# A one-step decoder trunk on one core: value and score products of sample attention issued in another order

## Chip, core and metric

The kernel runs on one core of a Trainium2 chip. The metric is the device time of one execution in microseconds (us), less being better.

## What is computed

One layer of a decoder trunk is applied to a prompt of 1024 tokens and to eight samples of four new tokens each, which have 1024 past tokens in a paged cache. The layer has a combined input projection, three mixers (native sparse attention, a gated linear recurrence, gated linear attention), merge gates, an output projection and an MLP. The change touches the sparse attention of the eight samples alone. Cut to what matters, the reference computes for each sample

```
q = pr['nsa_q'].reshape(DB, S, NSA_KV_HEADS, NSA_HPG, NSA_HEAD_DIM)
...
s_s = jnp.einsum('btghd,bgtkld->bghtkl', q, k_g) * scale + bias_s
p_s = _masked_softmax(s_s..., ...)
o_s = jnp.einsum('bghtkl,bgtkld->btghd', p_s.astype(v_g.dtype), v_g)
o_w = _nsa_window(q, pos_q, kv_w[:, :, 0], kv_w[:, :, 1], pos_k, rel_bias)
...
o = g[:, :, 0] * o_c + g[:, :, 1] * o_s + g[:, :, 2] * o_w
```

that is, scores against 32 compressed keys, 1024 + 4 selected keys and 512 + 4 window keys, a softmax for each of the three, and the probabilities times the values. With 8 heads and 4 new tokens a sample has 32 query rows.

## The kernel before

The kernel runs stage after stage; each is a block in which every engine has its own list of instructions and the engines meet at semaphores. The stages are front (norm, compressed keys), project_nsa, sample_attention, prompt_attention, lru, then gla, merge, output and MLP, and the final norm. All engines meet at the end of a block, so prompt_attention begins when sample_attention has ended on all of them.

**sample_attention** (L965) handles the samples in two halves (`hf`) of four (`u`); sample `b = 4*hf + u`. Its 32 query rows are columns of a matrix `qbd[:, b, :]` (128 x 32), which is the stationary operand of all score products, and the sample's results lie in the 32 PSUM partitions `r = 32u ... 32u+31`. So each half fills all 128 partitions, and each sample of a half uses 32 columns of TensorE's array of its own (a strip of columns, below). All these operands are float32; every product shows in the trace as two matmul instructions, called passes here, each with its weight load.

Per half, TensorE (PE) does the following in this order, and the numbers are the lines of the kernel before:

- For each sample, three groups `q` of four transposes of key pages into PSUM (L1064), each followed by four matmuls of another job (`fill`, L297, the merge gates' projection, float16, 24 matmuls to a chunk). Before a group it waits until ScalarE has copied an earlier group out of the PSUM bank (`kcopy`, L1062). Before a sample's first group it waits for its nine key loads (`key_in`, L1058).
- Then that sample's scores: compressed keys (L1074), new selected and new window keys (L1076, L1077), and three products of 512 keys each (L1080), each after the ScalarE copy of its keys (L1079).
- After four samples the gates (L1083), a chunk of fill, the importance sums (L1087), another chunk, the compressed values (L1095, four samples one after the other, 32 x 32 weights), the transposes of the probabilities (L1107), a chunk of fill.
- Then, after waits for all value loads of the half (L1113, L1114), the value products (L1116 to L1122): sample by sample, for the selected branch (`z = 0`) eight tiles of 128 keys and the four new keys, for the window branch (`z = 1`) four tiles and the four new keys. The tiles have 128 weight rows, the new keys have 4. The last one signals `o`.
- Half 0 then does one more chunk of fill, and both transpose the combined output (L1127).

**ScalarE** (ACT) copies each group of transposed keys into `kT` (L1146), which has two buffers, `b % 2`; from sample 2 on it waits until the scores that read the buffer are done (`score`, L1145). Between the copies of one sample and the next it issues, from its own queue, the window keys and three of the eight key pages of sample `b + 3` (L962, L956 in `other_keys`), and every second sample it evacuates a chunk of fill (L309). A new chunk of fill on PE waits for that evacuation.

**SyncE** (SP) issues the other five key pages of sample `b + 3` after the transposes of sample `b`, and two value pages of each sample. **GpSimd** (POOL) issues the other six value pages and the window values of each sample (L1010, L1047). The value tiles have one buffer a sample of a half, so POOL and SP issue the loads of half 1 only after `o` of half 0 (L1045, L1029).

**VectorE** (DVE) waits for the scores of a half (L1206), makes the softmaxes, and after `o` combines the three branches (L1253 to L1256).

Of the kernel before, what the change touches and what calls it, by code (L numbers as in the profile page):

```python
# [16 lines left out]
P = 128  # L17
D = 1024
KD = D // P
SEQ = 1024  # L20
NB = 8
NS = 4
# [9 lines left out]
NCB = SEQ // CB  # L32
# [932 lines left out]
def sample_attention(k, fill):  # L965


    nc, d = k.nc, k.d
    HS = 4
# [5 lines left out]
    s = {n: k.sem("sa_" + n) for n in names}  # L975
# [3 lines left out]
    with ExitStack() as es:  # L979
# [3 lines left out]
        kT = spare[:, 3072:3072 + 3072].rearrange("p (u n) -> p u n", u=2)  # L983
        vals = sb("vals", [P, HS, 12, P])
# [3 lines left out]
        PT = spare2[:, 1632:1632 + 14 * P].rearrange("p (j n) -> p j n", j=14)  # L988
        comb = spare2[:, 3500:3628]
        qbd, bias = sb("qbd", [P, NB, 32]), sb("bias", [P, 132])  # L990
# [61 lines left out]
        @block.tensor  # L1052
        def _(pe):
            pe.wait_ge(s["q"], 2)
            for hf in range(2):
                for u in range(HS):
                    b = hf * HS + u
                    pe.wait_ge(key_in[b % 3], 16 * 9 * (b // 3 + 1))  # L1058
                    for q in range(3):
                        n = 3 * b + q  # L1060
                        if n >= 2:
                            pe.wait_ge(s["kcopy"], n - 1)  # L1062
                        for j in range(4):
                            ins = nc.tensor.transpose(k.ps[:, BT + n % 2, j * P:(j + 1) * P], sample_keys(k, b)[:, 4 * q + j, :],  # L1064
                                                      k.c('ident'))
                        ins.then_inc(s["kturn"], 1)
                        fill.multiply(pe, PIECE)
                    if hf and u == 0:
                        pe.wait_ge(s["sprep"], 2 * hf)
                        pe.wait_ge(s["wprep"], 1)  # L1070
                        pe.wait_ge(s["cprep"], 2 * hf)
                        pe.wait_ge(s["fac"], 1)
                    r = slice(32 * u, 32 * u + 32)
                    nc.tensor.matmul(k.ps[r, BX, XC:XC + NCB], qbd[:, b, :], k.kcT[:, b, :], start=True, stop=True)  # L1074
                    new = slice(SEQ + b * NS, SEQ + (b + 1) * NS)
                    nc.tensor.matmul(k.ps[r, BX, XSN:XSN + NS], qbd[:, b, :], k.kT[:, 0, new], start=True, stop=True)  # L1076
                    nc.tensor.matmul(k.ps[r, BX, XWN:XWN + NS], qbd[:, b, :], k.kT[:, 1, new], start=True, stop=True)  # L1077
                    for q in range(3):
                        pe.wait_ge(s["kcopy"], 3 * b + q + 1)  # L1079
                        ins = nc.tensor.matmul(k.ps[r, BS + q if q < 2 else BW, :], qbd[:, b, :], kT[:, b % 2, q * 512:(q + 1) * 512],  # L1080
                                               start=True, stop=True)
                    ins.then_inc(s["score"], 1)
                nc.tensor.matmul(k.ps[:, BX, XG:XG + 24], k.c('tokrow', TS)[:, hf * P:(hf + 1) * P], k.gN[0:TS, NT, :],  # L1083
                                 start=True, stop=True).then_inc(s["gate"], 1)
                fill.multiply(pe, CHUNK)
                pe.wait_ge(s["csoft"], hf + 1)
                nc.tensor.matmul(k.ps[:, BX, XI:XI + NCB], k.c('headsum'), Cs, start=True, stop=True).then_inc(s["imp"], 1)  # L1087
                nc.tensor.transpose(k.ps[0:NCB, BO, 3 * P:], Cs, k.c('ident')).then_inc(s["cturn"], 1)
                fill.multiply(pe, CHUNK)
                pe.wait_ge(s["ccopy"], hf + 1)  # L1090
                if hf:
                    pe.wait_ge(s["comb"], 1)
                for u in range(HS):
                    b = hf * HS + u
                    nc.tensor.matmul(k.ps[32 * u:32 * u + 32, BO, 0:P], PTc[:, 32 * u:32 * u + 32], k.vcN[:, b, :],  # L1095
                                     start=True, stop=True)

                pe.wait_ge(s["kcopy"], 3 * (hf * HS + HS))
                for q in range(4):
                    pe.wait_ge(s["exp"], 3 * hf + (2 if q < 2 else 3))  # L1100
                    n = 4 * hf + q
                    if n >= 2:
                        pe.wait_ge(s["pcopy"], n - 1)
                    if q < 3:
                        for j in range(4):
                            src = Ss[:, (4 * q + j) * P:(4 * q + j + 1) * P] if q < 2 else Ws[:, j * P:(j + 1) * P]
                            ins = nc.tensor.transpose(k.ps[:, BT + q % 2, j * P:(j + 1) * P], src, k.c('ident'))  # L1107
                    else:
                        nc.tensor.transpose(k.ps[0:NS, BT + 1, 0:P], Ss[:, PAST:NK], k.c('ident'))
                        ins = nc.tensor.transpose(k.ps[0:NS, BT + 1, P:2 * P], Ws[:, WIN:WIN + NS], k.c('ident'))  # L1110
                    ins.then_inc(s["pturn"], 1)
                fill.multiply(pe, CHUNK)
                pe.wait_ge(val_in[hf], 16 * (9 - VA) * HS)  # L1113
                pe.wait_ge(val_sync[hf], 16 * VA * HS)  # L1114
                pe.wait_ge(s["pcopy"], 4 * hf + 4)
                for u in range(HS):  # L1116
                    b, r = hf * HS + u, slice(32 * u, 32 * u + 32)
                    for z, tiles in ((0, range(0, 8)), (1, range(8, 12))):
                        out = k.ps[r, BO, (z + 1) * P:(z + 2) * P]
                        for j in tiles:  # L1120
                            nc.tensor.matmul(out, PT[:, j, r], vals[:, u, j, :], start=(j == tiles[0]), stop=False)
                        ins = nc.tensor.matmul(out, PT[0:NS, 12 + z, r], k.vS[:, b, z, :], start=False, stop=True)  # L1122
                ins.then_inc(s["o"], 1)
                if not hf:
                    fill.multiply(pe, CHUNK)
                pe.wait_ge(s["comb"], hf + 1)
                nc.tensor.transpose(k.ps[:, BO, 3 * P:], comb, k.c('ident')).then_inc(s["oturn"], 1)  # L1127

        @block.scalar
        def _(act):  # L1130
# [4 lines left out]
            for hf in range(2):  # L1135
                for b in range(hf * HS, hf * HS + HS):
# [5 lines left out]
                    for q in range(3):  # L1142
                        act.wait_ge(s["kturn"], 3 * b + q + 1)
                        if b >= 2:
                            act.wait_ge(s["score"], b - 1)  # L1145
                        nc.scalar.copy(kT[:, b % 2, q * 512:(q + 1) * 512], k.ps[:, BT + (3 * b + q) % 2, :]).then_inc(s["kcopy"], 1)  # L1146
                    if b + 3 < NB:
                        other_keys(b + 3)
# [24 lines left out]
        def _(dve):  # L1173
# [29 lines left out]
            for hf in range(2):  # L1203
                if hf:
                    fill.split_lo(dve, 3)
                dve.wait_ge(s["score"], HS * (hf + 1))  # L1206
                dve.wait_ge(s["gate"], hf + 1)
                nc.vector.tensor_copy(xs[:, XG:XG + 24], k.ps[:, BX, XG:XG + 24])
                done(nc.vector.tensor_copy(xs[:, 0:40], k.ps[:, BX, 0:40]))
# [2081 lines left out]
```

## Time and profile before

| | us |
|---|---|
| median of 3 runs | 2123.66 |
| lowest and highest run | 2119.49, 2127.45 |
| span of the profiled execution | 2110.7 |
| TensorE busy in it | 1984.5 (94%) |
| mean granted TensorE clock in it | 0.984 |

The span runs from the first to the last instruction of one profiled execution. That execution has no separate device time in what was shown; the time of a run has some 9 to 17 us around the span, by the lowest and the highest run. Times in the rows below count from the span's start. L numbers are lines of the kernel; PEld are weight loads, which overlap the matmuls. The length of a row of the timeline reaches from the first start to the last end of the instructions merged in it, and the modelled end of a matmul overlaps the next one; paces are therefore read from start to start.

### The profile page before, as it was taken

The numbers are of one execution on the slowest core, as the hardware profiler recorded it, in microseconds if no ns is written. First come the engines' busy times: TensorE is split into PE (matmuls) and PEld (weight loads), VectorE is DVE, ScalarE is ACT, GpSimd is POOL, SyncE is SP. The second block draws the span as 40 slices with busy tenths as digits, with TensorE's granted clock in tenths as the row PEclk, the third lists the DMA queues.
The fourth block names the chain that finished last, engine by engine and source line by source line (L and its number), as shares of the span: only waits on it lengthen the run. The fifth ranks groups of instructions, "written<-read, shape, count | busy, mean of one in ns | idle before, by whom it ended". The sixth has DMA issues, their size and how long they took to land. (4 is left out here: it accounts for less than half of the span.)

```text
span 2110.7 us, 39418 instructions
## 1 busy us (share of the span) xinstructions
PE 1984.5 (94%) x15573; PEld 1405.0 (67%) x15573; DVE 1220.5 (58%) x2384; ACT 824.0 (39%) x1539; POOL 147.1 (7%) x168
## 2 busy tenths in 40 slices
PE   6899889699999998999999999999999999999998
PEld 5786545466666666556666666666786686687687
DVE  5331142588888885645242555576674674685585
ACT  4322232266666664363332333333322422422332
POOL 2300033400000000002001211000000000000000
PEclk9999999799999999999999999999999999999998
DMA  8702453111111102202202085201122122122112
GB/s 230 197 27 80 166 152 112 45 42 42 42 42 42 42 32 62 67 21 87 61 25 76 15 265 177 80 21 31 48 54 61 31 61 71 31 61 61 41 41 83
DMA packets 199906, 154.21 MB, mean 73 GB/s; under 512 B 10321, under 2 KB 185590, under 8 KB 199674
## 3 DMA queue, kind: packets, MB, share of 16 engines
q1 hardware_dynamic: 190522, 139.00, 22.2%
q0 software_dynamic: 4416, 10.57, 1.8%
q8 instruction: 118, 1.93, 0.4%
q10 hardware_dynamic: 4800, 2.30, 0.4%
q14 instruction: 50, 0.41, 0.1%
HBM read 124.66 MB, written 31.33 MB: 74 GB/s over the span
## 5 line engine op out<-in xcount | busy, mean ns | idle before, releaser
L225 PE MATMUL ps<-hH,wH 128*128 128x352 f16 x816 | 167.7, 315 | 3.9 <-DVE wL L175 2.5
L225 PE MATMUL ps<-hH,wL 128*128 128x352 f16 x816 | 167.5, 314 | 0.0
L225 PE MATMUL ps<-hL,wH 128*128 128x352 f16 x816 | 167.1, 314 | 0.0
L297 PE MATMUL ps<-hH,wH 128*128 128x352 f16 x480 | 151.7, 316 | 8.0 <-ACT cmpT L309 7.8
L2757 PE MATMUL ps<-arena,wH 128*128 128x264 f16 x1024 | 157.0, 276 | 1.5 <-DVE wL L2895 1.5
L297 PE MATMUL ps<-hL,wH 128*128 128x352 f16 x480 | 151.5, 316 | 0.0
L297 PE MATMUL ps<-hH,wL 128*128 128x352 f16 x480 | 151.3, 315 | 0.0
L2736 PE MATMUL ps<-hH,wH 128*128 128x352 f16 x720 | 146.6, 313 | 1.7 <-DVE wL L2889 1.7
L2736 PE MATMUL ps<-hL,wH 128*128 128x352 f16 x720 | 146.6, 313 | 0.0
L2736 PE MATMUL ps<-hH,wL 128*128 128x352 f16 x720 | 146.6, 313 | 0.0
L1441 DVE SCALAR_TENSOR_TENSOR oL<-ps,oL 128x512 f16<-128x512 f32 (+7 forms) x256 | 111.5, 456 | 50.6 <-ACT oL L1433 50.0
L204 DVE SCALAR_TENSOR_TENSOR wL<-w,wH 128x1024 f16<-128x1024 f32 x28 | 34.5, 1232 | 183.4 <-ACT wH L197 183.4
L2916 DVE TENSOR_TENSOR arena<-arena 128x1056 f32<-128x1056 f32 x32 | 40.3, 1258 | 153.0 <-ACT arena L2823 153.0
L1475 ACT ACTIVATE oL<-ps,pastat 128x640 f32<-128x640 f32 (+9 forms) x192 | 107.1, 558 | 49.6 <-DVE pastat L1512 42.7
L225 PEld LDWEIGHTS ps<-hH,wH 128*128 128x128 f16 x816 | 79.9, 99 | 48.9 <-issue 4.2
L2757 PEld LDWEIGHTS ps<-arena,wH 128*128 128x128 f16 x1024 | 99.9, 98 | 17.5 <-DVE wL L2895 2.6
L1433 ACT ACTIVATE oL<-ps 128x512 f16<-128x512 f32 (+7 forms) x256 | 98.2, 410 | 33.1 <-PE ps L1384 31.1
L1384 PE MATMUL ps<-cst,oL 128*128 128x128 f32 (+7 forms) x592 | 102.3, 283 | 7.1 <-DVE oL L1441 7.1
L225 PEld LDWEIGHTS ps<-hH,wL 128*128 128x128 f16 x816 | 80.2, 98 | 42.5
L225 PEld LDWEIGHTS ps<-hL,wH 128*128 128x128 f16 x816 | 80.1, 98 | 42.6
L1512 DVE TENSOR_REDUCE pastat<-ps 128x1 f32<-128x640 f32 (+9 forms) x192 | 101.8, 530 | 6.6
L2348 PE MATMUL ps<-oH,arena 128*128 128x352 f16 x576 | 102.5, 313 | 0.4 <-DVE arena L2368 0.4
(466 smaller groups left out, 4113.6 us busy)
## 6 DMA issues: line engine op xcount, KB each, us to landing
w<-in_mlp_w SPq DMA_DIRECT2D x64, 512.0 KB, 4.1
w<-in_w_in SPq DMA_DIRECT2D x36, 512.0 KB, 4.6
hH<-gates SPq DMA_DIRECT2D x24, 528.0 KB, 3.9
gates<-cmpT SPq DMA_DIRECT2D x20, 528.0 KB, 3.0
paw<-in_w_in SPq DMA_DIRECT2D x16, 512.0 KB, 4.6
hL<-in_w_branch SPq DMA_DIRECT2D x24, 256.0 KB, 4.0
arena<-xTd SPq DMA_DIRECT2D x8, 528.0 KB, 7.6
fxn<-in_x_prompt SPq DMA_DIRECT2D x8, 512.0 KB, 5.3
```

Of the source, the lines that this page charges most:

```text
L204: self.k.nc.vector.scalar_tensor_tensor(self.k.wL[:, slot % 2, :, :], self.k.w32[:, slot, :, :], WS, self.k.wH[:, slot % 2, :, :], ALU.mul ...
L225: ins = nc.tensor.matmul(k.ps[:, 3 * parity + c, 0:CH], w[:, kt, :], x[:, kt, c * CH:(c + 1) * CH], start=(kt == 0 and x is inH and w is w ...
L297: ins = k.nc.tensor.matmul(k.ps[:, self.bank, 0:CH], w[:, i % 2, kt, :], x[:, kt, c * CH:(c + 1) * CH], start=(m == 0), stop=(m == 3 * KD ...
L1384: ins = nc.tensor.transpose(k.ps[0:n, 4 + bank, u * P:(u + 1) * P], prob[:, j % 3, (a + u) * P:(a + u) * P + n], k.c('ident'))
L1433: nc.scalar.activation(probH[0:n, j % 3, a:a + len(tiles), :].rearrange("p u n -> p (u n)"), k.ps[0:n, 4 + bank, 0:w], ACT.Copy, scale=PS) ...
L1441: nc.vector.scalar_tensor_tensor(at[0], k.ps[0:n, 4 + bank, 0:len(tiles) * P], PS, at[1], ALU.mult, ALU.subtract).then_inc(low_out[bank], 1)
L1475: nc.scalar.activation(prob[:, j % 3, 0:width(j)], scores(j), ACT.Exp, bias=stat[:, NEG, j % 12:j % 12 + 1], accum_out=stat[:, SUM, j % 12 ...
L1512: ins = nc.vector.tensor_reduce(neg, sc, AX, ALU.max, negate=True)
L2348: ins = nc.tensor.matmul(k.ps[:, 3 * s + c, 0:CH], w[:, s, kt, :], x[:, 4 * z + kt, c * CH:(c + 1) * CH], start=(kt == 0 and w is wH and x ...
L2736: ins = nc.tensor.matmul(k.ps[:, 3 * p + c, 0:CH], w[:, p, kt, :], x[:, kt, c * CH:(c + 1) * CH], start=(kt == 0 and w is k.wH and x is k. ...
L2757: ins = nc.tensor.matmul(k.ps[:, 2 * (r % 4) + c, 0:N], w[:, r % 4, kt, :], x[:, c * N:(c + 1) * N], start=(kt == 0 and w is wH and part = ...
L2916: tt(sq[:, i % 3, :], sq[:, i % 3, :], sq[:, i % 3, :], ALU.mult).then_inc(sq_made, 1)
```

## The change

The value products of a half are issued key tile by key tile, with the four samples innermost: for each branch and each tile (the four new keys being the last) samples 0 to 3 follow each other. The score products are issued for two samples at a time: after the transposes of an even sample nothing is scored, and after those of the odd one the products of the two samples alternate. The `score` semaphore counts pairs, and the two waits on it are changed to match.

```diff
--- before.py
+++ after.py
@@ -1065,20 +1065,26 @@
                                                       k.c('ident'))
                         ins.then_inc(s["kturn"], 1)
                         fill.multiply(pe, PIECE)
-                    if hf and u == 0:
+                    if u % 2 == 0:
+                        continue
+                    if hf and u == 1:
                         pe.wait_ge(s["sprep"], 2 * hf)
                         pe.wait_ge(s["wprep"], 1)
                         pe.wait_ge(s["cprep"], 2 * hf)
                         pe.wait_ge(s["fac"], 1)
-                    r = slice(32 * u, 32 * u + 32)
-                    nc.tensor.matmul(k.ps[r, BX, XC:XC + NCB], qbd[:, b, :], k.kcT[:, b, :], start=True, stop=True)
-                    new = slice(SEQ + b * NS, SEQ + (b + 1) * NS)
-                    nc.tensor.matmul(k.ps[r, BX, XSN:XSN + NS], qbd[:, b, :], k.kT[:, 0, new], start=True, stop=True)
-                    nc.tensor.matmul(k.ps[r, BX, XWN:XWN + NS], qbd[:, b, :], k.kT[:, 1, new], start=True, stop=True)
+                    two = [(b - 1 + v, slice(32 * (u - 1 + v), 32 * (u + v)),
+                            slice(SEQ + (b - 1 + v) * NS, SEQ + (b + v) * NS)) for v in range(2)]
+                    for at, r, _ in two:
+                        nc.tensor.matmul(k.ps[r, BX, XC:XC + NCB], qbd[:, at, :], k.kcT[:, at, :], start=True, stop=True)
+                    for at, r, new in two:
+                        nc.tensor.matmul(k.ps[r, BX, XSN:XSN + NS], qbd[:, at, :], k.kT[:, 0, new], start=True, stop=True)
+                    for at, r, new in two:
+                        nc.tensor.matmul(k.ps[r, BX, XWN:XWN + NS], qbd[:, at, :], k.kT[:, 1, new], start=True, stop=True)
                     for q in range(3):
                         pe.wait_ge(s["kcopy"], 3 * b + q + 1)
-                        ins = nc.tensor.matmul(k.ps[r, BS + q if q < 2 else BW, :], qbd[:, b, :], kT[:, b % 2, q * 512:(q + 1) * 512],
-                                               start=True, stop=True)
+                        for at, r, _ in two:
+                            ins = nc.tensor.matmul(k.ps[r, BS + q if q < 2 else BW, :], qbd[:, at, :], kT[:, at % 2, q * 512:(q + 1) * 512],
+                                                   start=True, stop=True)
                     ins.then_inc(s["score"], 1)
                 nc.tensor.matmul(k.ps[:, BX, XG:XG + 24], k.c('tokrow', TS)[:, hf * P:(hf + 1) * P], k.gN[0:TS, NT, :],
                                  start=True, stop=True).then_inc(s["gate"], 1)
@@ -1113,13 +1119,12 @@
                 pe.wait_ge(val_in[hf], 16 * (9 - VA) * HS)
                 pe.wait_ge(val_sync[hf], 16 * VA * HS)
                 pe.wait_ge(s["pcopy"], 4 * hf + 4)
-                for u in range(HS):
-                    b, r = hf * HS + u, slice(32 * u, 32 * u + 32)
-                    for z, tiles in ((0, range(0, 8)), (1, range(8, 12))):
-                        out = k.ps[r, BO, (z + 1) * P:(z + 2) * P]
-                        for j in tiles:
-                            nc.tensor.matmul(out, PT[:, j, r], vals[:, u, j, :], start=(j == tiles[0]), stop=False)
-                        ins = nc.tensor.matmul(out, PT[0:NS, 12 + z, r], k.vS[:, b, z, :], start=False, stop=True)
+                for z, tiles in ((0, range(0, 8)), (1, range(8, 12))):
+                    for j in list(tiles) + [12 + z]:
+                        for u in range(HS):
+                            b, r = hf * HS + u, slice(32 * u, 32 * u + 32)
+                            prob, v = (PT[:, j, r], vals[:, u, j, :]) if j < 12 else (PT[0:NS, j, r], k.vS[:, b, z, :])
+                            ins = nc.tensor.matmul(k.ps[r, BO, (z + 1) * P:(z + 2) * P], prob, v, start=(j == tiles[0]), stop=(j >= 12))
                 ins.then_inc(s["o"], 1)
                 if not hf:
                     fill.multiply(pe, CHUNK)
@@ -1142,7 +1147,7 @@
                     for q in range(3):
                         act.wait_ge(s["kturn"], 3 * b + q + 1)
                         if b >= 2:
-                            act.wait_ge(s["score"], b - 1)
+                            act.wait_ge(s["score"], b // 2)
                         nc.scalar.copy(kT[:, b % 2, q * 512:(q + 1) * 512], k.ps[:, BT + (3 * b + q) % 2, :]).then_inc(s["kcopy"], 1)
                     if b + 3 < NB:
                         other_keys(b + 3)
@@ -1203,7 +1208,7 @@
             for hf in range(2):
                 if hf:
                     fill.split_lo(dve, 3)
-                dve.wait_ge(s["score"], HS * (hf + 1))
+                dve.wait_ge(s["score"], HS // 2 * (hf + 1))
                 dve.wait_ge(s["gate"], hf + 1)
                 nc.vector.tensor_copy(xs[:, XG:XG + 24], k.ps[:, BX, XG:XG + 24])
                 done(nc.vector.tensor_copy(xs[:, 0:40], k.ps[:, BX, 0:40]))
```

## Rows read from the trace of the kernel before

**Rows 1.** The page: its first line; engines' busy us, share of span, instructions.

```profile
span 2110.7 us, 39418 instructions
...
PE 1984.5 (94%) x15573; PEld 1405.0 (67%) x15573; DVE 1220.5 (58%) x2384; ACT 824.0 (39%) x1539; POOL 147.1 (7%) x168
```

**Rows 2.** PE timeline, values of half 0: start us, length, line, shapes, count.

```profile
312.32 1.93 PE L1121 MATMUL ps<-savals,oL 128*32 128x128 f32 x16
314.19 0.40 PE L1122 MATMUL ps<-vS,oL 4*32 4x128 f32 x2
314.52 1.06 PE L1121 MATMUL ps<-savals,oL 128*32 128x128 f32 x8
...
315.84 1.93 PE L1121 MATMUL ps<-savals,oL 128*32 128x128 f32 x16
...
326.39 0.32 PE L297 MATMUL ps<-hH,wH 128*128 128x352 f16 x1
```

**Rows 3.** Timeline of DVE: what takes over from the values of half 1.

```profile
385.94 0.35 DVE L1254 TENSOR_SCALAR oL<-ps,sast 128x128 f32<-128x128 f32 x1 [19.21 <-PE ps L1122]
```

**Rows 4.** Who waited for the last value products, L1122: us, times.

```profile
  POOL savals L1010: 20.6, 1
```

**Rows 5.** L1095 by stretch: us, PE busy (x running), PEld busy (x), PEclk, DMA.

```profile
305.14:305.17 0.03, 0.02 (x4) 0.03 (x4) 1.00 0.00 0
...
305.27:305.30 0.03, 0.03 (x8) 0.03 (x4) 1.00 0.88 239
```

**Rows 6.** Timeline of PE, L2149, 64x64 tiles in another stage.

```profile
1143.85 0.68 PE L2149 MATMUL ps<-arena 64*64 64x128 f32 x16
```

**Rows 7.** PE timeline, half 0: transposes, scores, fill of samples 1 to 3.

```profile
276.69 0.66 PE L1064 MATMUL ps<-cst,oH 128*128 128x128 f32 x4 [0.65 <-ACT oH L1146]
...
282.71 0.32 PE L297 MATMUL ps<-hH,wH 128*128 128x352 f16 x1 [1.29 <-ACT cmpT L309]
...
285.48 0.25 PE L1074 MATMUL ps<-kcT,saqbd 128*32 128x32 f32 x2
...
288.61 0.66 PE L1064 MATMUL ps<-cst,oH 128*128 128x128 f32 x4 [0.18 <-DMA oH<-in_cache_nsa_sel_kv]
```

**Rows 8.** ACT timeline, half 0, after the key copies of sample 0.

```profile
272.25 3.62 ACTq L956 DMA_DIRECT2D oH<-in_cache_nsa_sel_kv  x3
276.05 1.07 ACT L1146 COPY oH<-ps 128x512 f32<-128x512 f32 x2 [5.09 <-PE ps L1064]
```

**Rows 9.** Timeline of SP's queue, half 0: the key pages of sample 3.

```profile
279.86 6.33 SPq L956 DMA_DIRECT2D oH<-in_cache_nsa_sel_kv  x5
```

**Rows 10.** PE timeline, half 1: transposes of samples 5, 7; scores of 6.

```profile
339.40 0.66 PE L1064 MATMUL ps<-cst,oL 128*128 128x128 f32 x4 [0.67 <-ACT oH L1146]
...
346.71 0.25 PE L1074 MATMUL ps<-kcT,saqbd 128*32 128x32 f32 x2
...
349.60 0.66 PE L1064 MATMUL ps<-cst,oH 128*128 128x128 f32 x4
```

**Rows 11.** POOL timeline: first and last of 28 value loads of half 1.

```profile
327.89 0.54 POOL L1010 DMA_DIRECT2D savals<-in_cache_nsa_sel_kv  x1 [20.55 <-issue]
...
367.75 0.75 POOL L1047 DMA_DIRECT2D savals<-in_state_nsa_win_kv  x1
```

**Rows 12.** DMA issues, 326 to 374 us: count, KB each, median to landing.

```profile
savals<-in_state_nsa_win_kv POOLq DMA_DIRECT2D x4, 256.0 KB, 3.2
```

**Rows 13.** Timeline of PE: the first value products of half 1.

```profile
371.69 1.50 PE L1121 MATMUL ps<-savals,oL 128*32 128x128 f32 x12
```

**Rows 14.** Stretches: us, then PE, PEld, DVE, ACT, POOL busy (x), PEclk, DMA.

```profile
821.50:824.80 3.30, 0.00 (x1) 0.02 (x1) 0.28 (x1) 0.16 (x1) 0.00 (x0) 1.00 0.40 164
825.51:828.92 3.41, 3.41 (x19) 3.41 (x18) 2.50 (x4) 2.53 (x5) 0.00 (x0) 0.50 0.97 248
...
265.22:267.62 2.40, 0.01 (x2) 0.00 (x1) 1.15 (x9) 1.38 (x2) 0.00 (x0) 1.00 0.01 2
267.62:271.00 3.38, 3.38 (x28) 2.63 (x29) 3.19 (x4) 1.89 (x4) 1.22 (x2) 1.00 0.17 48
```

## The prediction, made before the change was run

> **What bounds the kernel now.** The page comes first: TensorE is busy for 94% of the span [rows 1], so a stage gets shorter only if TensorE has less to do in it or waits less. Next the timeline of TensorE over the value products of half 0 [rows 2]: they run from 312.32 to 326.39, 14.07 us, without a wait. The reader is to see the pattern: the first sample has 16 passes in 1.87 us (312.32 to 314.19, 0.117 us a pass), two with four weight rows in 0.33 us, then eight and two more, and the second sample starts at 315.84. So a sample takes 3.52 us and four take 14.08: nothing of one sample runs beside another, although each uses only 32 columns. In half 1 they run from 371.69 [rows 13] until VectorE takes over at 385.94 [rows 3]. These 28 us are the target.
>
> Then who waits for their end: POOL has waited 20.6 us to load the values of half 1 [rows 4]. Its 28 loads go out one by one from 327.89 to 367.75 [rows 11], and the last kind takes 3.2 us to land [rows 12]: 370.95, only 0.74 us before TensorE starts on them at 371.69 [rows 13]. In half 1 there are thus two chains of nearly equal length from `o` of half 0 to the value products, TensorE's own and POOL's loads.
>
> For the scores I read TensorE beside ScalarE. In half 0 TensorE waits for ScalarE's copy at 276.69 and for its evacuation at 282.71 [rows 7]; ScalarE itself stands idle 5.09 us before its copy at 276.05, since its queue is issuing key loads until 275.87 [rows 8]. The scores of sample 0 lie inside that time. Sample 3 starts at 288.61 on a DMA [rows 7], whose five pages SP issues from 279.86 to 286.19 [rows 9].
>
> **The change, part by part.** *Value products.* The count of passes stays; only the order changes. What it is worth hangs on whether the four strips run side by side. The same four strips do so in L1095: within 0.03 us four matmuls and four weight loads are running, and the next four matmuls appear 0.13 us later [rows 5]. There the weights have 32 rows, here 128. With 64 rows, the 16 passes of L2149 take 0.68 us in all, tail included [rows 6], against 1.87 at the pace of one strip [rows 2], so four tiles run beside each other for several rounds too. No row shows it with 128 rows. The bounds: one sample's time for all four, 3.52 us, and 14.07, no gain. I take the lower end, because L1095 uses the same strips with the same 128 columns [rows 5]: 3.52 plus about 0.1 for the staggered starts, 3.6. Gain in each half: 14.07 - 3.6 = 10.47.
>
> For such a packing the Trainium skill (TensorE: Matmul & The Clock Gate, Measured speedup vs the span model) gives 2.38 for three column tiles, which I scale to 3.2 for four as an estimate; the value products would then take 4.4 us a half and the whole time would be 2104.4. L1095 shows a closer packing [rows 5], and no row shows the 128-row case, so my sum stays with the rows.
>
> *Score products.* A sample's scores cost TensorE 2.89 us (346.71 to 349.60) [rows 10]. A pair costs between 2.89, two strips side by side, and 5.78, one after the other; as for the values I take the lower end, so each pair saves 2.89 of TensorE's time. I go through the four pairs, since what ends the waits decides:
> - Samples 0, 1: the third transposes of sample 1 wait for ScalarE's copy at 276.69, whether or not sample 0 was scored before. The pair then ends where sample 1 ended. Gain nothing; TensorE idles 0.65 + 2.89 = 3.5 us earlier on.
> - Samples 2, 3: the keys of sample 3 come from SP, whose issues do not wait for scores, so 288.61 stays. TensorE idles some 3.1 us from 285.48. Gain nothing.
> - Samples 4, 5: again the copy, at 339.40 with 0.67 us of wait [rows 10]. Gain nothing, idle 3.55 us.
> - Samples 6, 7: no loads are left for ScalarE to issue, so sample 7 follows at once: 2.89 us earlier. But TensorE then reaches the value products 2.89 us earlier against POOL's loads, and only 0.74 is free. Gain 0.74; it waits 2.15.
>
> The moved steps issue no DMAs. ScalarE's copies wait for pairs, but TensorE transposes a later pair only after the earlier scores, so nothing new queues behind that wait. POOL's and SP's loads for half 1 hang on `o` and move forward with it, with the same 43 us from the first issue to the last landing.
>
> *New idle times.* In one stretch TensorE idles 3.30 us and the granted clock of the 3.41 us soon after is 0.50 (1.2 in place of 2.4 GHz); after another, idle for 2.40 us, it stays 1.00 [rows 14]. The change makes three idles of about 3.1 to 3.55 us and one of 2.15. A stretch of 3.41 us at half clock does 1.7 us less work. Bounds: 0, and four such stretches, 6.8. After the first idle, 1.29 us of wait at 282.71 covers most of it [rows 7]; in half 1 the 2.15 us of wait for values does. If this cover is gone, each costs its 1.7. Left open is the one before sample 3; I take half of 1.7, a loss of 0.85.
>
> *The end of the stage.* VectorE's combine and the next stage wait for `o` of half 1, and nothing that is loaded stands between. So a shift there passes on in full.
>
> The sum: -10.47 (values, half 0) - 10.47 (half 1) - 0.74 (scores) + 0.85 (clock) = -20.8 us. The span would go from 2110.7 to 2089.9. The median of the runs, 2123.66, is 13 us more than this span, for what lies around it and for the spread of the runs (2119.49 to 2127.45); I subtract from the median: 2102.8.
>
> **Rivals.** *Two strips at a time.* With 128 weight rows only two strips might stream together. Then the values take 7.04 us a half, the gain is 7.03 each: -14.06 - 0.74 + 0.85 = -14, 2109.7. For it: L2149 has two tiles to a row half [rows 6]. Against it: L1095 has four at once [rows 5].
>
> *No overlap.* The weight loads might have to wait for the running matmuls. For it: no sample runs beside the next now [rows 2]. Against it: there four-row products stand between the samples, and a change of height costs time by itself (0.33 us for two passes against 0.23 at 0.117 each, so 0.10). There would be 4 such stretches a half instead of 16: -1.2 each, -2.4. The scores of a pair would take 5.8 us: +2.89 less the 1.29 of wait for samples 0, 1, and +2.89 each for the next two pairs; nothing for the last. Together +7.4 - 2.4 = +5, 2128.7, within what can be told. The Trainium skill (TensorE: Matmul & The Clock Gate, The mechanism) says that a weight load overlaps running matmuls only where their row groups differ; the four strips here have all rows in common, so by that rule this rival would come about. The trace does not agree: four weight loads on the same 32 rows run within 0.03 us, beside four matmuls [rows 5].
>
> *A drain at each change of strip*, the case on the other side. If each change of strip cost what a change of height does, 0.10, the values would pay 52 times a half: 5.2 less the 1.6 of the 16 old stretches, +7.2 in both. Each pair of scores has 12 products, 1.2, four times, on top of the +7.4 of no overlap: +12.2. Together +19.4, 2143. It passes 10.6 us from about 0.04 us a change on. Against it: L1095 changes strip from product to product, four within 0.03 us [rows 5].
>
> *The clock falls each time and nothing covers it*: 6.8 in place of 0.85, 2108.8. This is in the range.
>
> **How the numbers follow.** Forecast 0.77, two strips 0.09, no overlap 0.09, drain 0.03, something unseen 0.02. Time: the forecast's 2102.8. Low end: no loss by the clock (-0.85), and the 2.15 of waiting saved too if the loads land earlier: 2099.8; less the runs' spread of 4 us, 2096. High end: 2108.8 with all clock losses, 2109.7 with two strips, and some 2 of the spread: 2112. Outside are no overlap, the drain and a little besides. About 0.5% (10.6 us) is what a measurement of this kernel can tell from no change. Faster by more: the forecast with its clock losses and two strips, 0.87; within: no overlap and a little, 0.10; slower: the drain, 0.03.
>
> **What the profile after should show.** The value products of each half in 3.6 us, starts of four within some 0.03 us and rounds 0.11 apart; two strips would show as 7 us, no overlap as 13. The third transposes of samples 1 and 5 still waiting for ScalarE, now 3.5 us; sample 3 for a DMA, 3 us. TensorE waiting some 2 us for POOL's last load before the values of half 1. The clock at 0.50 after some of these idles. I am wrong if the value products keep their 14 us, if the scores of a pair take 5.8, or if the block ends later for a load.

## The result, and the profile after

The changed kernel takes 2100.39 us (median of 4 runs, 2096.74 to 2102.65) against 2121.57 for the kernel before (4 runs, 2117.92 to 2127.45): a ratio of 0.9888 [0.9852, 0.9923], that is 21.2 us less, with an interval of 16 to 31. Measured a second time (e11 below), it gave 0.9897 [0.9881, 0.9914]. The forecast was 2102.8, that is 20.8 us less than the median of before that it started from, 2123.66.

The page of after, to be laid beside [rows 1]:

```profile
span 2094.9 us, 39418 instructions
...
PE 1961.3 (94%) x15573; PEld 1392.9 (66%) x15573; DVE 1220.5 (58%) x2384; ACT 824.7 (39%) x1539; POOL 147.3 (7%) x168
```

The instructions are the same in number; TensorE is busy for 23.2 us less. The spans of the two profiled executions differ by only 15.8 us. Part of that is no matter of the change: in the execution of after the stages ahead of sample_attention took 3.25 us longer (its first transpose starts at 270.87, before at 267.62 [rows 14]). So from here on I measure the **stage**: from that first transpose to the first matmul of prompt_attention. It took 125.63 us before and 107.27 after, 18.4 less, and all that follows took 1717.5 and 1716.7. Another part is that the profile of before shows a quick execution: a run's time is 1.7 to 2.4 us longer than its span wherever both are recorded, not 9 to 17 as the section on the time before has it, so a span of 2110.7 stands for some 2113 us (an estimate), below all four runs of before.

The timeline of TensorE over the value products of half 0, which answers to [rows 2]:

```profile
318.54 1.95 PE L1127 MATMUL ps<-savals,oL 128*32 128x128 f32 x64
320.42 0.42 PE L1127 MATMUL ps<-vS,oL 4*32 4x128 f32 x8
320.77 1.08 PE L1127 MATMUL ps<-savals,oL 128*32 128x128 f32 x32
321.78 0.42 PE L1127 MATMUL ps<-vS,oL 4*32 4x128 f32 x8
322.14 0.32 PE L297 MATMUL ps<-hH,wH 128*128 128x352 f16 x1
```

Before, 1.93 us held 16 passes of one sample; now 1.95 us hold 64 of four. The half takes 3.6 us (318.54 to 322.14) in place of 14.07. Stretches of the same line (busy time of PE and of PEld, with the number running, then the granted clock and the DMA share), as [rows 5] had them for L1095:

```profile
318.53:318.57 0.04, 0.03 (x4) 0.03 (x5) 1.00 0.79 317
318.57:318.66 0.09, 0.09 (x4) 0.09 (x8) 1.00 1.27 516
318.66:318.70 0.04, 0.04 (x8) 0.04 (x9) 1.00 0.51 211
```

Within 0.04 us four matmuls and five weight loads run, each on 128 rows; the next four matmuls come 0.13 us after the first, and 16 such rounds take 1.88 us (318.54 to 320.42).

The timeline of TensorE over the scores, which answers to [rows 7, 10]; in brackets what ended the wait:

```profile
281.55 1.11 PE L1064 MATMUL ps<-cst,oH 128*128 128x128 f32 x4 [3.69 <-ACT oH L1151]
...
284.11 4.59 PE L1086 MATMUL ps<-oH,saqbd 128*32 128x512 f32 x12
...
291.79 0.60 PE L1064 MATMUL ps<-cst,oH 128*128 128x128 f32 x4
...
296.82 0.66 PE L1064 MATMUL ps<-cst,oH 128*128 128x128 f32 x4 [2.80 <-ACT oH L1151]
298.32 4.32 PE L1086 MATMUL ps<-oH,saqbd 128*32 128x512 f32 x12
...
335.15 0.70 PE L1064 MATMUL ps<-cst,oL 128*128 128x128 f32 x4 [3.71 <-ACT oH L1151]
...
337.29 3.61 PE L1086 MATMUL ps<-oH,saqbd 128*32 128x512 f32 x12
...
347.39 2.75 PE L1086 MATMUL ps<-oH,saqbd 128*32 128x512 f32 x12
...
367.02 1.95 PE L1127 MATMUL ps<-savals,oL 128*32 128x128 f32 x64 [0.91 <-DMA savals<-in_state_nsa_win_kv]
...
378.14 0.19 PE L1380 MATMUL ps<-kcH,oH 128*128 128x4 f16 x1 [5.80 <-POOL oH L1350]
```

Three things are to be seen. TensorE waits for ScalarE before the third transposes of samples 1, 3 and 5, for 3.69, 2.80 and 3.71 us. The four pairs do the same twelve products, yet the rows last 4.59, 4.32, 3.61 and 2.75 us. And the value products of half 1 wait for POOL's last load, as forecast, but only 0.91 us. ScalarE's own timeline ahead of the first wait, in the first two lines, is that of [rows 8], shifted; the last two are those ahead of the second wait:

```profile
277.10 3.63 ACTq L956 DMA_DIRECT2D oH<-in_cache_nsa_sel_kv  x3
280.91 1.07 ACT L1151 COPY oH<-ps 128x512 f32<-128x512 f32 x2 [5.09 <-issue]
...
292.71 3.24 ACTq L956 DMA_DIRECT2D oL<-in_cache_nsa_sel_kv  x3
296.18 1.07 ACT L1151 COPY oH<-ps 128x512 f32<-128x512 f32 x2 [4.20 <-issue]
```

ScalarE idles 5.09 and 4.20 us, until its queue has issued its key pages. SP issues the five key pages of sample 3 from 12.24 us after the stage's start, as before [rows 9]:

```profile
283.11 6.33 SPq L956 DMA_DIRECT2D oH<-in_cache_nsa_sel_kv  x5
```

The stretches of after behind the waits (columns as in [rows 14]) tell why equal rows differ in length:

```profile
284.00:288.63 4.63, 4.63 (x24) 1.01 (x20) 3.23 (x4) 0.55 (x1) 1.61 (x3) 0.58 0.60 179
296.82:302.57 5.75, 5.75 (x33) 1.96 (x33) 0.00 (x0) 1.43 (x3) 2.37 (x4) 0.70 1.02 306
335.15:340.83 5.68, 5.68 (x32) 2.01 (x33) 0.72 (x1) 1.57 (x3) 2.15 (x4) 0.70 0.33 92
340.83:350.07 9.24, 9.24 (x74) 5.88 (x73) 0.00 (x0) 4.07 (x7) 3.44 (x6) 1.00 0.38 109
```

The granted clock is 0.58, 0.70 and 0.70 where the first three pairs run, and 1.00 for the last. The records of the clock show falls to half speed from 10.15 us after the stage's start for 6.83 us, from 27.22 for 3.41, and from 64.76 for 3.41; a fourth lies at its very start (-0.09, for 3.41). Before, there is none up to the stage's last 5 us, in which one begins in both kernels, behind the value products.

### The profile page after: what moved, and what is told of

Same layout as the page of the kernel before. It is cut to its first block and busy times, and to the rows that moved or that the text cites. A ratio compares the mean times of both kernels' runs of the same rounds, so it can differ in the third digit from the quotient of the medians.

```text
span 2094.9 us, 39418 instructions
## 1 busy us (share of the span) xinstructions
PE 1961.3 (94%) x15573; PEld 1392.9 (66%) x15573; DVE 1220.5 (58%) x2384; ACT 824.7 (39%) x1539; POOL 147.3 (7%) x168
## 3 DMA queue, kind: packets, MB, share of 16 engines
q8 instruction: 118, 1.93, 0.4%
## 5 line engine op out<-in xcount | busy, mean ns | idle before, releaser
L2921 DVE TENSOR_TENSOR arena<-arena 128x1056 f32<-128x1056 f32 x32 | 40.3, 1258 | 152.9 <-ACT arena L2828 152.9
L1480 ACT ACTIVATE oL<-ps,pastat 128x640 f32<-128x640 f32 (+9 forms) x192 | 107.2, 558 | 49.5 <-DVE pastat L1517 42.6
L225 PEld LDWEIGHTS ps<-hL,wH 128*128 128x128 f16 x816 | 80.2, 98 | 42.6
L225 PEld LDWEIGHTS ps<-hH,wL 128*128 128x128 f16 x816 | 80.2, 98 | 42.4
```

Of the source, the lines that this page charges most:

```text
L225: ins = nc.tensor.matmul(k.ps[:, 3 * parity + c, 0:CH], w[:, kt, :], x[:, kt, c * CH:(c + 1) * CH], start=(kt == 0 and x is inH and w is w ...
L1480: nc.scalar.activation(prob[:, j % 3, 0:width(j)], scores(j), ACT.Exp, bias=stat[:, NEG, j % 12:j % 12 + 1], accum_out=stat[:, SUM, j % 12 ...
L2921: tt(sq[:, i % 3, :], sq[:, i % 3, :], sq[:, i % 3, :], ALU.mult).then_inc(sq_made, 1)
```

## The experiments

Each ratio sets a kernel against the kernel before, measured beside it on the same chip. Besides the ratio, the table gives for each profiled execution the stage and its four parts: from the first transpose to the first value product of half 0; the value products of half 0, first to last start; from there to the first ones of half 1; and those of half 1.

| kernel | ratio [95%] | to values 0 | values 0 | to values 1 | values 1 | stage |
|---|---|---|---|---|---|---|
| before | 1 | 44.70 | 13.87 | 45.50 | 13.87 | 125.63 |
| the change | 0.9888 [0.9852, 0.9923] | 47.67 | 3.40 | 45.08 | 3.40 | 107.27 |
| e11, the change again | 0.9897 [0.9881, 0.9914] | 47.54 | 3.40 | 44.46 | 3.40 | 106.52 |
| e1, values only | 0.9899 [0.9871, 0.9927] | 46.15 | 3.40 | 45.50 | 3.40 | 106.18 |
| e2, scores only | 1.0010 [0.9984, 1.0036] | 47.49 | 13.87 | 45.05 | 13.87 | 127.97 |
| e3, two strips | 0.9935 [0.9907, 0.9963] | 47.83 | 6.89 | 44.54 | 6.89 | 113.85 |
| e6, filled waits | 0.9911 [0.9879, 0.9943] | 46.08 | 3.40 | 44.87 | 3.40 | 105.62 |
| e4, last pair only | 0.9898 [0.9883, 0.9912] | 48.44 | 3.40 | 44.94 | 5.01 | 109.51 |
| e5, e4 + SP | 0.9916 [0.9902, 0.9929] | 48.37 | 3.40 | 49.71 | 3.40 | 112.60 |
| e8, e6 + SP | 0.9914 [0.9900, 0.9927] | 46.24 | 3.40 | 49.91 | 3.40 | 110.67 |
| e9, e5 + store first | 0.9880 [0.9849, 0.9911] | 46.22 | 3.40 | 42.48 | 3.40 | 103.21 |
| e12, e9 again | 0.9890 [0.9874, 0.9906] | 48.59 | 3.40 | 44.12 | 3.40 | 107.22 |
| e10, e8 + store first | 0.9887 [0.9855, 0.9919] | 48.57 | 3.40 | 44.11 | 3.40 | 107.19 |

What stands after the values of half 1 (to prompt_attention) is the rest of the stage, 7.7 to 7.9 us. The first part depends on the execution too: TensorE idles 1.7 to 5.0 us just ahead of the stage, and in all profiles but those of before and e1 the clock then falls around its first transposes, for 3.41 or 6.83 us. The instructions up to there are the same in all kernels, and e4, which pairs nothing in half 0, shows it as well; so the pairs don't make it.

### e1 and e2: each part alone

e1 is the kernel before with the new value loop alone; e2 is the changed kernel with the old value loop.

```diff
-                for u in range(HS):
-                    b, r = hf * HS + u, slice(32 * u, 32 * u + 32)
-                    for z, tiles in ((0, range(0, 8)), (1, range(8, 12))):
...
+                for z, tiles in ((0, range(0, 8)), (1, range(8, 12))):
+                    for j in list(tiles) + [12 + z]:
+                        for u in range(HS):
...
```

> Value products as in the change, scores as before. The stage is read from the first key transpose to the first matmul of prompt attention: 125.6 us before, 107.3 with the change. Theory (all of the gain is the four strips of the value products; pairing the scores only makes idle time, after which the clock falls): value products 3.6 us a half, stage 125.6 - 2 x 10.5 = 104.7, so 2 to 3 us less than with the change, and no half clock inside the stage before its end. Rival (pairing the scores gives part of the gain): stage 108 to 110, longer than with the change.

> Scores in pairs as in the change, value products as before. Theory: value products 14.1 us a half; half 0 comes 1 to 3 us later to its value products than before (44.7 us from the stage's first transpose), half 1 gains at most 0.7; stage 126 to 128.5 against 125.6 before: no gain, a small loss. Rival (pairing gives 2.9 us where the pair lies on the path): stage 119 to 123.

Alone, the value loop gives 0.9899 [0.9871, 0.9927], the whole gain. Alone, the pairing gives 1.0010 [0.9984, 1.0036]: nothing. e2's TensorE shows the wait of after at the same place, with ScalarE as its releaser:

```profile
282.79 0.90 PE L1064 MATMUL ps<-cst,oH 128*128 128x128 f32 x4 [3.67 <-ACT oH L1152]
...
285.14 3.40 PE L1086 MATMUL ps<-oH,saqbd 128*32 128x512 f32 x12
```

e1 keeps the old scores, and the stage has no long wait between its pairs. Yet the clock fell there too, after a stretch in which TensorE was busy for about half the time (columns as in [rows 14]):

```profile
326.00:329.38 3.38, 1.76 (x19) 1.22 (x19) 1.70 (x7) 3.18 (x7) 1.64 (x3) 1.00 0.31 92
329.38:332.79 3.41, 3.41 (x15) 2.05 (x14) 0.37 (x1) 1.01 (x3) 0.00 (x0) 0.50 0.38 121
```

It fell on transposes and fill ahead of the values of half 0 and cost about 1.5 us there (46.15 against 44.70), by which the stage, 106.18, is longer than the theory's 104.7. What follows: the gain comes from the value loop, and the clock can fall in this stage without the pairing.

### e3: two strips

```diff
-                for z, tiles in ((0, range(0, 8)), (1, range(8, 12))):
...
+                for u0 in (0, 2):
+                    for z, tiles in ((0, range(0, 8)), (1, range(8, 12))):
+                        for j in list(tiles) + [12 + z]:
+                            for u in (u0, u0 + 1):
...
```

> The change, but with only two samples innermost in the value products (samples 0 and 1 of the half through all tiles, then 2 and 3). Theory (each strip runs its own passes at 0.109 us, whatever runs beside it): value products 2 x 3.55 = 7.1 us a half, stage 107.3 + 7 = 114.3. Rival (the gain comes from fewer changes between products of 128 and of 4 rows, not from strips side by side): with 8 such stretches a half in place of 4 the value products stay within 0.5 us of the change's 3.6.

The timeline of TensorE, half 0:

```profile
319.69 1.94 PE L1128 MATMUL ps<-savals,oL 128*32 128x128 f32 x32
321.56 0.41 PE L1128 MATMUL ps<-vS,oL 4*32 4x128 f32 x4
...
323.23 1.94 PE L1128 MATMUL ps<-savals,oL 128*32 128x128 f32 x32
...
326.78 0.32 PE L297 MATMUL ps<-hH,wH 128*128 128x352 f16 x1
```

The length of the long row stays at 1.94 us with 32 passes in it as with 16 [rows 2] and 64. First to last start is 6.89 us, about twice the 3.40 and half the 13.87; the rival, which had the half within 0.5 us of 3.6, is out. So the time of a half goes as the number of rounds, and each round takes one sample's time however many strips it has, up to four. The ratio, 0.9935, lies between those of one and of four strips, 13.8 us below before.

### e6: the waits filled

This kernel has 16 or 20 matmuls without a use (into PSUM columns that are free) ahead of each of the three waits for ScalarE, so that TensorE isn't idle there. Nothing else differs from the changed kernel.

```diff
                         n = 3 * b + q
+                        if q == 2 and b in (1, 3, 5):
+                            for _ in range(16 if b == 3 else 20):
+                                nc.tensor.matmul(k.ps[:, BX, 128:480], k.hH[:, 0, 0:P], k.hH[:, 0, 0:352], start=True, stop=True)
```

> The change, and matmuls into unused PSUM columns (20, 16 and 20 of 128x352, float16, about 0.15 us each) where TensorE idles before the third group of transposes of samples 1, 3 and 5. Nothing reads their results. Theory (the pairs cost time because these idles bring the half clock): granted clock 1.00 through the scores, a pair's 512-key products 2.75 us in all four pairs in place of 4.59, 4.32 and 3.61, stage 2 to 3 us shorter than with the change, 104.5 to 105.5. Rival (the pairs wait for ScalarE's copies in any case, the clock is a bystander): clock 1.00, but the stage stays at 107 or grows.

The timeline of TensorE, with one of the three groups of fillers (291.50):

```profile
281.55 2.75 PE L1089 MATMUL ps<-oH,saqbd 128*32 128x512 f32 x12
...
291.50 2.55 PE L1063 MATMUL ps<-hH 128*128 128x352 f16 x16
...
295.24 2.75 PE L1089 MATMUL ps<-oH,saqbd 128*32 128x512 f32 x12
...
333.51 2.75 PE L1089 MATMUL ps<-oH,saqbd 128*32 128x512 f32 x12
...
363.77 1.95 PE L1130 MATMUL ps<-savals,oL 128*32 128x128 f32 x64 [2.31 <-DMA savals<-in_state_nsa_win_kv]
```

All four pairs now take 2.75 us, as they do in e8 and e10 below, which have the same fillers. The clock is at half at the start of the stage, for 3.41 us, and then not before its last 6.2 us. Half 0 reaches its values at 46.08 instead of 47.67. So the idles, not the paired products, brought the falls on the pairs, and these cost half 0 about 1.6 us. In half 1 little is won: the wait for POOL's loads grows from 0.91 to 2.31 us. The stage is 105.62 us against 107.27 and 106.52 in the two profiles of the change; on the whole kernel's time, 0.9911 [0.9879, 0.9943], that can't be told.

### e4: the last pair alone

e1, with samples 6 and 7 scored as a pair and all others as before.

```diff
+                    if b == NB - 2:
+                        continue
+                    group = [(at, slice(32 * (at % HS), 32 * (at % HS) + 32), slice(SEQ + at * NS, SEQ + (at + 1) * NS))
+                             for at in ((b - 1, b) if b == NB - 1 else (b,))]
...
-                    ins.then_inc(s["score"], 1)
+                    ins.then_inc(s["score"], len(group))
```

> Value products as in the change; scores sample by sample as before, but for samples 6 and 7, which are scored as a pair. The time from the last value product of half 0 to the first of half 1 was 45.5 us both before and with the value products alone changed. Theory (the last pair saves TensorE 2.9 us, but POOL's loads of half 1 land only 0.7 us before they are needed): 44.8 us, with a wait of about 2.2 us for the value loads, and a stage of 104 if no half clock falls into it. Rival (the loads are not that late): 42.6 us and no such wait.

From half 0's last value product to half 1's first it took 44.94 us, against 45.50 in e1: 0.56 less, where the pair saves 2.89 of work. TensorE waited the rest out:

```profile
373.43 3.48 PE L1126 MATMUL ps<-savals,oL 128*32 128x128 f32 x64 [2.38 <-DMA savals<-in_state_nsa_win_kv]
```

What had been 1.95 us took 3.48. The stretches of that execution (columns as in [rows 14]) show the idle and the clock behind it:

```profile
371.04:373.42 2.38, 0.01 (x1) 0.00 (x0) 0.00 (x0) 0.55 (x1) 0.00 (x0) 1.00 0.65 229
373.42:378.60 5.18, 5.17 (x112) 4.19 (x112) 0.00 (x0) 0.00 (x0) 0.00 (x0) 0.67 0.14 54
```

Here the idle of 2.38 us ahead of the values was followed by a fall; in e6 one of 2.31 was not.

### e5 and e8: one load in seven from POOL to SP

To shorten POOL's row of 28 loads to 24, SP issues three instead of two of each sample's eight value pages in half 1, in e4 (then e5) and in e6 (then e8).

```diff
-        KA, VA = 5, 2
+        KA, VA, VAS = 5, 2, (2, 3)
...
-                val_pages(sp, b, 0, VA, val_sync)
+                val_pages(sp, b, 0, VAS[1], val_sync)
...
-                val_pages(pool, b, VA, PAGES, val_in)
+                val_pages(pool, b, VAS[b // HS], PAGES, val_in)
```

> As the kernel with the last pair alone, and in half 1 SP issues three value pages of each sample and POOL five, in place of two and six. POOL then issues 4 loads less, 1.6 us each. Theory (POOL's chain of loads is what takes the last pair's gain): from the last value product of half 0 to the first of half 1 42.6 us, no wait for a load, stage 101.8 if no half clock falls into it. Rival (the loads wait for DMA bandwidth, not for POOL's issuing): still 44.8.

> The kernel with the matmuls in the idle stretches, and SP issuing three value pages of each sample in half 1. Theory: the 2.31 us of wait for value loads goes; from the last value product of half 0 to the first of half 1 42.6 us in place of 44.9, stage 103.3 in place of 105.6. Rival (DMA bandwidth): no change of either.

This went against the theories and the rivals alike: instead of 2 us less or no change, the part between the halves got about 5 us longer (49.71 and 49.91). The cause is in the rows of e8. First who waited for whom on TensorE (us, times, longest):

```profile
PE ps L297 <- ACT cmpT L309: 7.3, 1, 7.3
```

Then ScalarE's and SP's timelines:

```profile
356.77 0.55 ACT L309 ACTIVATE cmpT<-ps,vec 128x352 f32<-128x352 f32 x1 [9.36 <-DMA gates<-cmpT]
```

```profile
334.50 18.55 SPq L1010 DMA_DIRECT2D savals<-in_cache_nsa_sel_kv  x12
353.26 0.34 SPq L314 DMA_DIRECT2D gates<-cmpT  x1
```

SP's queue takes 18.55 us to issue twelve value pages, and only then issues the store of a finished chunk of fill. ScalarE may not evacuate the next chunk before that store has read its buffer, and TensorE may not start another chunk before the evacuation. In the changed kernel, with eight pages, TensorE waits 0.40 us for that evacuation. In e4 and e6, also with eight, it is 1.30 and 0.98, so there the store is a little late already, but the wait for POOL's loads comes after it and hides it. In e8 twelve pages make it 7.29, in e5 7.27. So the loads were taken from the queue that TensorE waited for and put onto one in which a store had to go out behind them.

### e9 and e10: the store first

In e5 and e8 the store is moved ahead of SP's wait for `o` and the twelve pages.

```diff
+            fill.store(sp, 1)
             sp.wait_ge(s["o"], 1)
...
                 val_pages(sp, b, 0, VAS[1], val_sync)
-            fill.store(sp, 1)
```

> The kernel with the last pair alone and three value pages a sample on SP in half 1, and SP now issues the store of the second gate tile before it waits for the value products of half 0, not behind the value pages. Theory (the 7.3 us were ScalarE waiting for that store, queued behind the longer row of pages; POOL's loads are what limits the last pair): no such wait, from the last value product of half 0 to the first of half 1 42.6 us, stage 101.8 if no half clock falls into it. Rival (DMA bandwidth): the store's wait goes, but the time stays at 44.8 with a wait for value loads.

> The kernel with the matmuls in the idle stretches and three value pages a sample on SP, with the same store first. Theory: from the last value product of half 0 to the first of half 1 42.6 us, stage 103.3, against 105.6 with two pages. Rival (DMA bandwidth): 44.9 with a wait of 2.3 us.

SP, POOL (its first and last load of half 1) and TensorE in e9:

```profile
335.37 0.34 SPq L314 DMA_DIRECT2D gates<-cmpT  x1
336.67 18.46 SPq L1010 DMA_DIRECT2D savals<-in_cache_nsa_sel_kv  x12
```

```profile
322.73 0.54 POOL L1010 DMA_DIRECT2D savals<-in_cache_nsa_sel_kv  x1 [11.62 <-issue]
...
355.76 0.75 POOL L1047 DMA_DIRECT2D savals<-in_state_nsa_win_kv  x1
```

```profile
363.48 1.96 PE L1126 MATMUL ps<-savals,oL 128*32 128x128 f32 x64
```

The last load of POOL is issued at 355.76 and the values start at 363.48 without a wait. Between the halves it takes 42.48 us, 2.46 less than in e4, about e4's wait of 2.38. POOL's row of loads got 7 us shorter: from its first to its last issue it takes 33.03 us here and 40.05 in e4 (330.22 to 370.27). So the cap on the last pair was the pace at which POOL issues its loads, not what the DMAs could move, for the same pages now land in time. The store first without the moved loads was not run; the wait that it shortens is the one for the evacuation, not the one for POOL's loads.

e10 has no wait for a load either, but 44.11 us in place of the theory's 42.6, and a stage of 107.19, not 103.3. The clock fell 32.0 and 90.0 us after the stage's start, for 3.41 us each, both times outside the pairs, on fill and transposes, after stretches of 3.41 us in which TensorE was busy for 1.71 and 1.82 us. The filled waits do not keep off such falls. Of e9's stage of 103.21 nothing can be told on the whole time: 0.9880 against 0.9888 for the change, with intervals several times wider than that difference.

### e11 and e12: the change and e9 again, side by side

These are the changed kernel and e9 once more, without any edit, measured side by side.

> The change itself, beside the kernel with the last pair and the store first, on one chip. Theory (the idles that the pairs make bring the half clock each time, not by the accident of one execution): again half clock in the scores of samples 0 and 1, 2 and 3, 4 and 5, stage 106.5 to 108. Rival (it was that execution): fewer, stage 104.5 or less.

> The kernel with the last pair, three value pages on SP and the store first, a second time, beside the change. Theory: no half clock in the scores but for what comes from ahead of the stage, from the last value product of half 0 to the first of half 1 42.5 us, stage 102 to 104, and some 3 us (0.15%) less time than the change, which the intervals may not part. Rival: as long as the change, 106 or more.

The change gave 0.9897 [0.9881, 0.9914], e9 0.9890 [0.9874, 0.9906]: no difference that can be measured. In e12 the stage took 107.22 us, as its rival had it and not its theory (102 to 104), where the same kernel took 103.21 in e9; it had 6.83 us of half clock at its start and two more stretches of 3.41 later, where e9 had one of 3.41 in all (each up to the end of the value products). Such an execution costs what the moved page saved. In e11 the clock fell at 10.01 (6.83 us), 27.08 and 64.62 us after the stage's start, each within 0.15 us of its place in the first profile of the change: so these three come with the kernel's own pattern of idles, as the theory of e11 had it.

## Why the prediction was right

The time, 2100.39, lies 2.4 us from the forecast; the gain of 21.2 lies 0.4 from the forecast's 20.8. That it is so near is chance, since the interval of the gain reaches from 16 to 31 us. The mechanism is what held. Step by step:

- **Values, -10.47 a half: held.** 14.07 became 3.6, the value taken. The bound came from L1095 with 32 rows [rows 5], and the packing holds for 128 rows as well. That e1 has the whole gain and e3 a gain in proportion shows that this is the cause. "Two strips" and "no overlap" are out, as is the drain: 32 products, each on another strip than the one before it, take as long as 8 on one strip (1.95 and 1.93 us).
- By the rule of the Trainium skill (TensorE: Matmul & The Clock Gate, The mechanism) that a weight load overlaps running matmuls only where the row groups differ, the four strips would not have overlapped; the stretches at 318.53 and 318.66 show that they do, on the same 128 rows, with four matmuls and eight weight loads in the 0.09 us between them. The estimate of 4.4 us a half from a table of the Trainium skill (TensorE: Matmul & The Clock Gate, Measured speedup vs the span model) was too long by 0.8; the measured packing is 13.87 to 3.40 from first to last start, a factor of 4.1.
- **Scores, pairs 0,1 / 2,3 / 4,5, no gain: held, and one reason failed.** The idles were 3.69, 2.80 and 3.71, forecast as 3.5, 3.1 and 3.55. That these pairs gain nothing is seen most directly where no clock falls on them: e6, with pairs, reaches the values of half 0 after 46.08 us, and e9, which scores half 0 sample by sample, after 46.22, both with 3.41 us of half clock at the start; in half 1, e6 (44.87) and e4 (44.94) agree too. But the step "the keys of sample 3 come from SP, ... so 288.61 stays" failed: sample 3's first transposes at 291.79 did not wait, and its third ones at 296.82 waited for ScalarE, as in the other two pairs. SP issued these pages as far into the stage as before, but TensorE came later: it began the last transposes of sample 2 19.89 us after the stage's start (290.76) instead of 16.73, held up by the falls of the clock at the start and on the first pair, and at 291.79 the pages had landed. (e6, with the fall at the start alone, began them after 18.39 us and then waited 0.38 us for that DMA.) ScalarE issues three key pages behind the last copy of each sample, here from 292.71, and copies on at 296.18; TensorE, which now goes straight from sample 2 to sample 3, has to wait for that. The sum is not touched.
- **The last pair, -0.74, capped by POOL's loads: held.** Against e1's 45.50, e4 has 0.56 less, e6 0.63, and the changed kernel 0.42 and 1.04 in its two profiles. e4 and e6 have a wait of 2.38 and 2.31 us where 2.15 was forecast. In the changed kernel itself the wait is 0.91, and 0.31 in e11, since the fall of the clock in pair 4, 5 had already delayed TensorE. That POOL's issuing sets the cap is shown by e9.
- **The clock, +0.85: mis-sized.** The step took one uncovered idle at half of 1.7 us. There were three falls, not one in doubt, and the first was 6.83 us long, twice what the step reckoned for one; the cover of 1.29 us [rows 7] was too thin for it. Against e6 they cost about 1.6 us in half 0 (47.67 less 46.08; 47.54 in e11). In half 1 no cost can be told (45.08, and 44.46 in e11, against 44.87): there the wait for POOL's loads covered the fall, as the step had said.

With these sizes, -10.47 - 10.47 - 0.4 (half 1, 45.08 less 45.50) + 1.6 = -19.7 for the stage. The profiled stages differ by 18.4; the remaining 1.4 us I put down to the fall at the stage's start, for which the forecast had no term. It isn't the pairs': e6 has it (46.08 against 44.70 before), and so has e9, where half 0 is scored as before (46.22). Only one execution of before was profiled, so how often the kernel before has such a fall is not shown. The medians, 21.2 and 22.8 us apart in the two comparisons, agree with this within their intervals; to tell 19.7 from 20.8 is beyond them.

What stays open is why the clock falls behind one idle of 2.38 us (e4) and not behind others of 2.31 (e6) and 2.40 [rows 14].

## What to carry to other kernels

Where products with few output columns run one group after the other, put the groups that use different columns of TensorE's array next to each other in the order of issue: four strips took the time of one here, with all 128 rows in use. Before pairing work to save an engine's time, look at what ends the wait behind it; three of four pairs saved nothing, as ScalarE's queue set the pace, and the fourth ran into POOL's. And before a load is moved to another queue, look at what else has its turn there: a store behind four more pages cost 7.3 us until it was put first.

## What was not expected

- The stretch of half clock on the first pair lasted 6.83 us, twice the 3.41 of [rows 14], and it came at the same place in two executions of the changed kernel (10.15 and 10.01 us after the stage's start, with idles of 3.69 and 3.70 us there).
- The clock also fell without a long idle, behind 3.38 us in which TensorE was busy for 1.76 (e1, 40.3 us after the stage's start). e4, e5 and e12 have a fall at nearly the same place (42.4, 42.3 and 42.7), e10 has one at 32.0, the kernel before has none.
- An execution of the same kernel can take 4 us more in this stage alone (103.21 and 107.22) by such stretches, so that edits worth 2 us here can be seen in the rows and not in the medians.
- Four strips of 32 columns with 128 rows each showed no cost of their own: 64 passes in 1.95 us, 16 in 1.93 [rows 2].
